# A two-block network on one core: span products from two rounded parts, padding a block ahead, residuals begun early

### Which function is being tuned?

```python
# first network, hybrid layer: attention heads and a grouped-norm SSM branch share one output projection
x = x + gate * (concat(attention, rms_norm(y_ssm)) @ w_out)

# last layer, HGRN2 branch (gla_chunk_scan): per-channel decay
cum   = cumsum(log_f)                              # within a chunk of 128 tokens
decay = exp(cum[t] - cum[s])                       # t >= s
attn  = einsum('td,sd,tsd->ts', q, k, decay)
o     = (q * exp(cum)) @ state + attn @ v

# last layer, DeltaNet branch: inputs
qkv = silu(short_conv(concat(q, k, v)))            # 3x3 taps over a 4x64 grid, 3 taps over the context
q, k = l2_normalize(q), l2_normalize(k)
# ... gated delta recurrence over chunks ...
ox = concat(gated_head_norm(hgrn), gated_head_norm(delta, z))
x = x + gate * (ox @ w_out)
```

### Which lines change?

In the recurrence, log decays and span matrices are rounded into fp32r copies: ScalarE writes the high part of the 128x2048 log decays and a copy of the span matrices between gate blocks, VectorE writes the low part (value minus high part) in place of the log decays. Each span product is then the sum of two fp32r products, high and low part, in the same bank.

In the convolution blocks ScalarE pads two blocks first, and then pads block `o+2` right after block `o` is summed and before its silu; for blocks 10 and 11 it pads at the end of a turn. The roots of the lengths move from turn 9 to turn 8, the decays' exponentials from turn 2 to turn 1.

`residual_begin` issues the first four products of a bank. `ssm_norm` issues it for banks 2 to 7 in place of its `keep_busy` calls; the last head norm, now written out without its two meetings, issues it for banks 3 to 7 between its own products. `residual` then adds the missing four. One meeting is added after the recurrence.

```diff
--- before.py
+++ after.py
@@ -369,7 +369,15 @@
 
     proj_out, added = signal("residual_products"), signal("residual_added")
 
-    def residual(feats, tiles, mod, gate):
+    def residual_begin(feats, tiles, banks):
+
+        for j in banks:
+            tile, c = tiles(j)
+            pe.wait_ge(*has_landed(tile))
+            for k in range(KB // 2):
+                mm(psum[j][:, 0:T], proj(tile)[:, k, c:c + P], feats[:, k, :], start=k == 0, stop=False, skip_group_check=True)
+
+    def residual(feats, tiles, mod, gate, begun=()):
 
         base = uses["residual"]
         uses["residual"] += KB
@@ -379,8 +387,10 @@
                 tile, c = tiles(j)
                 if j == 0 or tiles(j - 1)[0] != tile:
                     pe.wait_ge(*has_landed(tile))
-                product(psum[j][:, 0:T], [(proj(tile)[:, k, c:c + P], feats[:, k, :])
-                                          for k in range(KB)]).then_inc(proj_out, 1)
+                for k in range(KB // 2 if j in begun else 0, KB):
+                    ins = mm(psum[j][:, 0:T], proj(tile)[:, k, c:c + P], feats[:, k, :], start=k == 0, stop=k == KB - 1,
+                             skip_group_check=j in begun)
+                ins.then_inc(proj_out, 1)
 
         def on_dve():
             for j in range(KB):
@@ -1412,6 +1422,9 @@
     rs = in_qkv(2 * T).rearrange("p (g t) -> p g t", g=2)
     y_normed = signal("y_normed")
 
+    def hyo_tiles(j):
+        return START["hyo"] + j // TB, (j % TB) * P
+
     def ssm_norm():
         q0, s0, r0 = rooted(2, 2, 2)
 
@@ -1424,11 +1437,11 @@
                 act.activation(rs[:, g, :], psum[g][:, 0:T], ACT.Sqrt, bias=eps, scale=1.0 / T).then_inc(std_done, 1)
 
         def on_pe():
+            residual_begin(feats, hyo_tiles, (2,))
             for g in range(2):
-                keep_busy(6)
                 pe.wait_ge(sq_done, q0 + g + 1)
                 product(psum[g][:, 0:T], [(ones, sq[:, 2 * g + k, :]) for k in range(2)]).then_inc(sum_done, 1)
-            keep_busy(12)
+            residual_begin(feats, hyo_tiles, (3, 4, 5, 6, 7))
 
         def on_dve():
             for g in range(2):
@@ -1446,7 +1459,7 @@
     ssm_norm()
     pe.wait_ge(y_normed, 4)
     pe.wait_ge(std_done, uses["roots"])
-    x_added, bank_read = residual(feats, lambda j: (START["hyo"] + j // TB, (j % TB) * P), mods[0], 2)
+    x_added, bank_read = residual(feats, hyo_tiles, mods[0], 2, (2, 3, 4, 5, 6, 7))
 
     take.at = 0
     h = take(KB * T).rearrange("p (k t) -> p k t", k=KB)
@@ -1561,6 +1574,7 @@
     qh = take(4 * T).rearrange("p (j t) -> p j t", j=4)
     vh = take(2 * 512).rearrange("p (n c) -> p n c", n=2)
     kh = take(2 * 1024).rearrange("p (n c) -> p n c", n=2)
+    lf_at = take.at
     lf_buf = take(2 * 1024)
     lf = lf_buf.rearrange("p (n c) -> p n c", n=2)
     Sh = [[take(512) for _ in range(2)] for _ in range(2)]
@@ -1571,6 +1585,10 @@
     kd = [E[d].rearrange("p l t -> p (l t)")[:, 0:512] for d in range(2)]
     vh_c = flat(qh).rearrange("p (n c) -> p n c", n=2)
     kh_c, lf_c = (arena[:, below + n * 2048:below + (n + 1) * 2048].rearrange("p (n c) -> p n c", n=2) for n in range(2))
+
+    lf_low, spans_r, lf_high = (nc.alloc_sbuf_tensor_at(name, [P, 2048], F32R, offset=BELOW + 4 * at)[:, :] for name, at in (
+        ("log_decays_low", lf_at), ("spans_rounded", below), ("log_decays_high", below + 2048)))
+    lf_split = Signal(decays_out, 8)
     eth = [tiny(4) for _ in range(2)]
     gate_out, v_copied, gate_ln = signal("gate_products"), signal("gate_v_copied"), signal("gate_ln")
     gate_diff, gate_key, gate_min = signal("gate_diff"), signal("gate_keys"), signal("gate_min")
@@ -1783,6 +1801,11 @@
                 qgz_act(o)
                 if o in (4, 6):
                     state_act(5 if o == 4 else 6)
+                if o == 7:
+                    act.wait_ge(gate_diff, 8)
+                    act.copy(lf_high, lf_buf).then_inc(lf_split.sem, 1)
+                if o == 8:
+                    act.copy(spans_r, par[:, AT["spanF"][0]:AT["spanF"][0] + 2048]).then_inc(lf_split.sem, 1)
 
         def on_dve():
             for c in range(2, 6):
@@ -1808,6 +1831,8 @@
             keys_dve(6)
             state_dve(5)
             state_dve(6)
+            dve.wait_ge(*lf_split(1))
+            dve.tensor_tensor(lf_low, lf_buf, lf_high, SUB).then_inc(V.sem, V.one())
 
         on_pe()
         on_act()
@@ -1843,11 +1868,12 @@
                 ins = pe.transpose(b[0][:, d * P:(d + 1) * P], kh[:, n, d * 512 + h * P:d * 512 + (h + 1) * P], ident)
             ins.then_inc(k_turned, 1)
             for d in range(2):
-                f = lf[:, n, d * 512 + h * P:d * 512 + (h + 1) * P]
+                at = n * 1024 + d * 512 + h * P
                 for half in range(2):
                     if d:
                         pe.wait_ge(span_exp, 4 * unit + half + 1)
-                    mm(b[1 + half], f, spans[d][:, half * 512:(half + 1) * 512]).then_inc(span_out, 1)
+                    span = spans_r[:, d * 1024 + half * 512:d * 1024 + (half + 1) * 512]
+                    product(b[1 + half], [(part[:, at:at + P], span) for part in (lf_high, lf_low)]).then_inc(span_out, 1)
 
         def act_keys(unit):
             n, h, u, cols, b = place(unit)
@@ -2056,17 +2082,7 @@
 
         return squares, roots, sums, spread, invert, outputs
 
-    def head_gate(o, gate, weight, out_, take):
-        sq, rs = take(4 * T), take(4 * T)
-        squares, roots, sums, spread, invert, outputs = head_gate_parts(o, gate, weight, out_, sq, rs, (0, 1, 2))
-        meet()
-        squares()
-        roots()
-        sums()
-        spread()
-        invert()
-        outputs()
-        meet()
+    meet()
 
     meet()
 
@@ -2252,21 +2268,26 @@
 
             gates_begin_act()
             hg_squares()
+            act.wait_ge(padded, 4)
             hg_roots()
-            act.wait_ge(padded, 4)
+            padding(0)
+            padding(1)
             for o in range(DN_BLOCKS):
                 dst = parts(o)[2]
-                if o >= 9:
-                    copying(o - 1)
-                padding(o)
-                if o == 2:
+                if o == 1:
                     gates_end_act()
                 act.wait_ge(dn_sum, o + 1)
+                if o + 2 < DN_BLOCKS and o not in (8, 9):
+                    padding(o + 2)
                 act.activation(dst, dst, ACT.Silu).then_inc(dn_silu, 1)
                 if o < 8:
                     squares_act(o)
-                if o == 9:
+                if o == 8:
                     length_roots_act()
+                if o >= 9:
+                    copying(o - 1)
+                if o in (8, 9):
+                    padding(o + 2)
             copying(11)
 
         def on_dve():
@@ -2539,9 +2560,25 @@
             recur(step)
     meet()
     take.at = mark0 + 4 * T
-    head_gate(od, zs2, "dn_norm", od, take)
     out2 = START["out2"]
-    x_added, bank_read = residual(feats, lambda j: (out2, j * P) if j < TB else (out2 + 1, (j - TB) * P), mods[2], 2)
+
+    def out2_tiles(j):
+        return out2 + j // TB, (j % TB) * P
+
+    sq_dn, rs_dn = take(4 * T), take(4 * T)
+    dn_squares, dn_roots, dn_sums_pe, dn_spread, dn_invert, dn_outputs = head_gate_parts(od, zs2, "dn_norm", od, sq_dn, rs_dn,
+                                                                                       (0, 1, 2))
+    dn_squares()
+    dn_roots()
+    residual_begin(feats, out2_tiles, (3,))
+    dn_sums_pe()
+    residual_begin(feats, out2_tiles, (4, 5))
+    dn_spread()
+    residual_begin(feats, out2_tiles, (6, 7))
+    dn_invert()
+    dn_outputs()
+    pe.wait_ge(gated, 4)
+    x_added, bank_read = residual(feats, out2_tiles, mods[2], 2, (3, 4, 5, 6, 7))
 
 
 
@@ -2621,7 +2658,7 @@
     y_put, side_out, side_high, side_clear = (Signal(xs_turned, 5), Signal(xs_copied, 5), Signal(state_out, 6),
                                               Signal(xw_done, 6))
     numbered, tokens_turned, tokens_copied = Signal(cb_out, 4), Signal(cb_done, 8), Signal(m_done, 8)
-    group_known, perm_known, ranked, put_ready = (Signal(decays_out, 8), Signal(decays_exp, 8), Signal(ce_out, 4),
+    group_known, perm_known, ranked, put_ready = (Signal(decays_out, 10), Signal(decays_exp, 8), Signal(ce_out, 4),
                                                   Signal(ce_exp, 4))
     back_out, back_copied, gates_known, slot_gates_out = (Signal(ce_done, 4), Signal(y_out, 2), Signal(y_done, 9),
                                                           Signal(wend_done, 1))
```

### What does the profiler show before the change?

One profiled execution on the slowest core, in us unless ns is written; L12 is line 12 of the kernel. 1 busy time (PEld: TensorE's weight loads), 2 busy tenths in 40 slices (PEclk: granted clock), 3 DMA queues, 4 the chain that ended last, 5 costly groups with the idle time before them and its releaser, 6 DMA issues. The chain is left out here.

```text
span 1956.4 us, 23994 instructions
## 1 busy us (share of the span) xinstructions
PE 1800.4 (92%) x9830; PEld 1500.7 (77%) x9830; DVE 1207.1 (62%) x1871; ACT 590.0 (30%) x722; POOL 108.1 (6%) x252
## 2 busy tenths in 40 slices
PE   7999898999999999999998798797989899989996
PEld 2667587999888799989885564597888788878885
DVE  1465835999655498972124766666672554387884
ACT  1121213333200233335242222200001443376672
POOL 0210000111100000000002300000000000000000
PEclk9897999999899899998899988899898799999999
DMA  9762005888554567750041001000000454398981
GB/s 402 258 264 87 1 1 196 320 322 316 230 224 176 204 244 274 277 203 1 1 194 65 1 1 65 1 1 1 1 1 0 172 191 154 130 360 327 343 344 65
DMA packets 39553, 313.90 MB, mean 160 GB/s; under 512 B 4384, under 2 KB 4384, under 8 KB 20896
## 3 DMA queue, kind: packets, MB, share of 16 engines
q1 hardware_dynamic: 20736, 243.35, 31.9%
q0 software_dynamic: 18720, 69.21, 9.8%
HBM read 311.50 MB, written 1.05 MB: 160 GB/s over the span
## 5 line engine op out<-in xcount | busy, mean ns | idle before, releaser
L151 PE MATMUL bank<-arena,ring 128*128 128x256 f32 (+2 forms) x1520 | 387.9, 417 | 13.1 <-PEq L224 4.8
L151 PEld LDWEIGHTS bank<-arena,ring 128*128 128x128 f32 x1520 | 290.7, 197 | 99.3 <-issue 52.2
L151 PE MATMUL bank<-arena 128*128 128x128 f32 (+5 forms) x2132 | 292.4, 300 | 42.1 <-DVE arena L1928 12.3
L151 PEld LDWEIGHTS bank<-arena 128*128 128x128 f32 (+3 forms) x2132 | 256.6, 194 | 66.2 <-DVE arena L1928 13.9
L151 PE MATMUL bank<-ffn_in_parts,gate_up_high 128*128 128x512 f32 x704 | 248.4, 395 | 0.0
L2781 DVE TENSOR_TENSOR expert_low<-ring,expert_high 128x2048 fp32r<-128x2048 f32 x96 | 215.5, 2288 | 46.8 <-ACT expert_high L2777 46.8
L151 PE MATMUL bank<-ffn_in_parts,ring_low 128*128 128x256 f32 x704 | 197.4, 280 | 0.0
L2777 ACT CAST expert_high<-ring 128x2048 fp32r<-128x2048 f32 x96 | 178.5, 1911 | 61.3 <-PE bank L151 58.5
L442 DVE SCALAR_TENSOR_TENSOR arena<-arena,silu_c 128x1024 f32<-128x1024 f32 x126 | 156.2, 1280 | 6.3 <-DMA arena<-back 6.2
L151 PE MATMUL bank<-par,arena 128*128 128x1 f32 (+6 forms) x856 | 147.3, 312 | 9.8 <-ACTq L224 2.9
L151 PEld LDWEIGHTS bank<-ffn_in_parts,gate_up_high 128*128 128x128 f32 x704 | 132.2, 188 | 28.2 <-issue 0.5
(11 more groups left out here) (306 smaller groups left out, 2342.6 us busy)
## 6 DMA issues: line engine op xcount, KB each, us to landing
ring<-stream SPq DMA_DIRECT2D x43, 3072.0 KB, 10.9
ring<-moe SPq DMA_DIRECT2D x96, 1024.0 KB, 4.9
arena<-back POOLq DMA_DIRECT2D x128, 512.0 KB, 5.0
par<-params SPq DMA_DIRECT2D x1, 2818.0 KB, 17.7
ring<-stream SPq DMA_DIRECT2D x1, 2048.0 KB, 25.2
x<-xin SPq DMA_DIRECT2D x1, 1024.0 KB, 5.1
arena<-ctx SPq DMA_DIRECT2D x1, 1024.0 KB, 7.1
arena<-ctx POOLq DMA_DIRECT2D x1, 1024.0 KB, 5.2
```

The lines of the kernel that those rows point to most:

```text
L151: return pe.matmul(out_, lhsT, rhs, start=start, stop=stop, **kw)
```

### How long did it take before?

| | |
|---|---|
| median of three runs | 1962.96 us (1960.19 to 1966.13) |
| the profiled execution's own time | 1958.42 us |
| its span | 1956.4 us |
| mean granted TensorE clock | 0.942 of full speed |
| hybrid layer's norm and residual | 265.4 to 301.9 us of the span |
| gates in front of the recurrence, up to the meeting | to 1039.4 |
| recurrence | 1039.5 to 1133.1 |
| convolution blocks with the turned keys | 1133.1 to 1246.9 |
| last head norm and residual | 1472.6 to 1512.3 |

### What was predicted before the run?

TensorE, busy for 92% of the span, was taken to bound the kernel. Terms 4.9 + 4.5 + 6.7 + 7.4 = 23.5 us, taken from 1962.96, gave 1939 us, range 1931 to 1948.

### What happened to the run time?

Faster: a run takes 0.88% less time than it did.

| | before | after |
|---|---|---|
| median of the runs beside each other (four each) | 1962.86 us | 1945.48 us |
| lowest to highest | 1960.19 to 1966.13 | 1943.31 to 1946.80 |
| ratio, 95% interval | | 0.9912 [0.9899, 0.9925] |
| profiled execution, span | 1956.4 us | 1943.1 us |
| mean granted TensorE clock | 0.942 | 0.940 |

The change makes the kernel faster by 17.4 us (14.7 to 19.8 by the interval). The forecast was 1939, a gain of 23.5; the measured time lies 6.5 us above it and inside the range of 1931 to 1948. In a second series of five runs the same kernel gave 0.9891 [0.9871, 0.9910], which is 21.4 us by the ratio and 17.9 by the medians.

What follows compares the result with a forecast made beforehand.

Steps and rivals of the forecast that it cites:

- A: Recurrence, span products as two fp32r products: 4.9 us won, between 1.5 and 7.8.
- the pivot: Steady recurrence: span products are last by 0.71 us, which is what each of six periods can win.
- the collision: Recurrence: VectorE's scaling runs 0.71 us more beside GpSimd's, giving 0.3 us back per period.
- the milder price: Recurrence: overlap of VectorE's and GpSimd's scaling costs about 0.4 us per overlapped us, not a whole-instruction lock.
- cold recurrence: Rival, recurrence: TensorE rests more and falls to half clock, periods 2.1 us longer, total 1954 us; chance 0.04.
- B: Convolution blocks, padding ahead: 4.5 us won, between 1.3 and 8.7.
- the replay: End of the convolution stage, recomputed step by step at full clock: block 11 begins 8.7 us earlier.
- clock and queues take B: Rival, convolution stage: TensorE cold from the first turn to product 11, gain only 1.3 us, total 1943; chance 0.16.
- the prediction's own sign: Convolution stage: block 11 no more than 2 us earlier in its stage would show the prediction wrong.
- the lower price: Convolution stage: a cold TensorE stretch costs about 1.9 us, against about 3.7 if cold from the first turn.
- C: First residual, 48 records issued in place of dummy records: 6.7 us won, TensorE without a gap.
- D: Last residual begun at ScalarE's square: 7.4 us won, at worst 5.5 if the clock falls at the sums.

Runs made afterwards that it cites:

- mended kernel: Changed kernel plus unread products in TensorE's convolution-stage waits and two small silus that load the table early; 1936.58 us, 0.9865 of the kernel before.
- only_b: Kernel before with only the convolution padding moved a block ahead; ratio 0.9973 to the kernel before.
- fill_a: Changed kernel plus unread products in TensorE's two longest waits of a recurrence period; 0.9886 of the kernel before.
- pool_a: Changed kernel with GpSimd's scaling of the second direction held back until VectorE has scaled the first; 0.9860 of the kernel before.
- after_again: Changed kernel run again with no edit; 0.9891 of the kernel before.
- only_a: Kernel before with only the recurrence's two-part fp32r span products; ratio 0.9986 to the kernel before.
- only_c: Kernel before with only the first residual begun early; ratio 0.9973 to the kernel before.
- only_d: Kernel before with only the last residual begun early, two meetings removed and one added; ratio 0.9965 to the kernel before.
- pool_before: Kernel before, float32 span products kept, with GpSimd's second direction held back until VectorE has scaled the first; ratio 0.9984 to the kernel before.
- order_b: Changed kernel with GpSimd held back, recurrence output fills, small silus, and lengths moved behind the last convolution products with new fills; 1920.66 us, 0.9781 of the kernel before.

### Why was the prediction right, and where its sum was off?

**A, the pivot.** Right: 0.23 us from record to record, and TensorE no longer last. The 1.6 us of work that left each unit were worth less than the 0.71 us by which the span products had been last. Two small terms stand against it: the scalings beside GpSimd went from 1.11 to 1.47 (0.36 where 0.3 was put), and the sixteen level records take 2.05 where they took 1.95 (0.10): their first weight load began at 1086.44, with the first product at 1086.45, where before it began 0.43 ahead (1085.39 for 1085.82). That gives 0.71 - 0.36 - 0.10 = 0.25 a period, and the periods differ by 0.26, for the forecast 0.4, so that 10.17 lies just above the 9.7 to 10.1 that the prediction named; the test without the collision, 0.43 back, shows the larger term. The prediction's 0.4 us per overlapped us was some 0.5. By the Trainium skill, SBUF — State Buffer, "SBUF: two separate sides" (whoever starts first holds the shared port pair for a whole instruction) a period would, by the prediction's estimate, have gained 0.15: the 0.26 measured lies between that and the milder price.

**A, the term that was left out.** "Against: the longest rest, 1.6 us, does not grow, and the clock was 1.00 over it" was the ground for giving a cold recurrence 0.04. The longest rest did not grow (1.57), but a second one did, from 0.48 to 0.84 before the second level products, two of 0.28 were added, and TensorE's work between them shrank. The clock fell twice in seven units, at 0.7 and 1.3 us each, not throughout at 2.1. With the rests filled it did not fall. So the rival was right in kind and wrong in size. It was not new either: the old recurrence met one fall in three of its five profiled executions, at 1.7 us each, and the prediction compared with one that had none.

The 3.3 us that A's stretch lacks (92.0 for a forecast 88.7) add up so: 0.8 in the periods without a fall (0.26 for 0.4, six times); 1.6 for the two falls, 1.9 less the 0.3 that came back in the period of 9.88; 0.2 in the second unit, which came 2.3 us earlier after the stage's start (12.8 for 15.1) where the sum has 2.5; and 0.6 behind the last period, where nothing offsets the longer step beside GpSimd and the added meeting costs 0.2. The six periods together took 62.7 us, before 62.6. What A won in this execution it won in the first unit.

**B, the mechanism.** Right in order and durations: block 11 at 90.6 in the mended kernel for 90.4 in the replay, the two waits 2.49 and 2.68 for 2.8. VectorE ran without a gap only up to block 5, not 7: it waited 0.99, 1.49 and 1.94 us before blocks 6, 7 and 8, since TensorE's products pace it there (one every 7.3 to 7.8 us), and that cost nothing. The whole kernel's profile lies at the price of the rival "clock and queues take B", which left B 1.3 us: two cold stretches, from the first turn on, and block 11 won 0.9. By the prediction's own sign (no more than 2 us) B failed here; B alone, with 6.7 us won at block 11, did not. Against the replay block 11 came 7.7 us late. In after's rows: product 9 began 1.4 late, of which the table load's wait is 1.21; the turn and sums 1.8; product 10 2.8; the turn and spreads before product 11 1.6. Together 7.6. So the 4.5 in the sum, two falls "at a little over the lower price", was a choice between prices by which executions differ: with the order of B and no fill for it the stage took 108.7, 110.5, 112.1, 114.4 and 115.0 us (in only_b, fill_a, pool_a, after and after_again). That B alone gave 5.3, near the 4.5, is in part luck.

**B, the table load.** One step failed outright: "ScalarE pads block o+2 as soon as block o is summed", taken as free for TensorE. Before, the load of silu's table stood directly ahead of the wait that silu had, in 9.94 us of idle time; with the padding in between, it stands behind the wait, and TensorE waits 1.21 us for it before the length sums. The prediction counted the later load, before block 9's silu, and not this one.

**B, what follows the last block.** "What follows the last block is unchanged" looks wrong by 1.5 us: from block 11 to the end of the stage 16.3 us for 14.8. The last turn and its spreads were at half clock in both (3.62 us for the spreads). The difference is the sixteen records behind them, the turned keys, timeline of TensorE, before and after:

```profile
1244.00 1.97 PE L2322 MATMUL bank<-par,arena 128*128 128x128 f32 x16 [0.78 <-DVE arena L2176]
```

```profile
1233.25 3.67 PE L2343 MATMUL bank<-par,arena 128*128 128x128 f32 x16 [0.78 <-DVE arena L2192]
```

It isn't B's: in only_a, only_c, only_d and pool_before, which keep the old stage, these records took 3.67 or 3.68 too. Before's profile was the exception, and the sentence holds. With fills the part took 12.7.

**C.** Right but for the clock at its start: 5.0 us of 6.7 here. The first sixteen records, eight of the residual and the eight of the sums of squares, take 5.24 us, where they took 3.56 in the one execution that began at full clock (order_b), and that one gave all 6.7. In before's profile nearly all records ahead of the residual were at full clock; in the four others with the old stretch (only_a, only_b, only_d and pool_before) a part of them was not, and it took 37.4 to 37.8.

**D.** Right in each row: 31.3 us for a forecast 31.5, no wait before the banks were through, no cold start.

**The sum.** With each part alone, by the ratios, A came 2.2, C 1.4 and D 0.5 us under their terms and B 0.8 over, together 20.2 for 23.5. In the whole kernel's profile C and D carry the result: they give 12.6 of the 13.6 us in the touched stretches, A 1.6, B a loss of 0.6. The remaining distance to the medians' 17.4 is mostly that before's profiled execution lay 4.4 us under the median, which the prediction had set aside rightly: its first residual, its recurrence and its turned keys met the lower clock less than others did. What stays open is why B alone met one fall of the clock up to block 11 and the whole kernel two, with the same waits; the trace doesn't show what sets the moment of a fall, and the untouched inverse stage also moves by up to 3.5 us between executions.

### What carries over to other kernels?

Cutting the work of the engine that is last is worth only the time by which it is last, and then the next engine's own collisions start to count: in the steady period here the shorter span products alone gave 0.26 us and the end of the GpSimd overlap alone 0.09, both together 0.69 (10.43 to 9.74). When an edit turns one long wait of TensorE into several short ones, price the clock for each and for what follows them, and fill the short ones with products that nobody reads: the fills and the table load together took 11 to 12 us out of the stage (114.4 and 115.0 to 103.3), the reordering alone 5.1. Don't take one profiled execution of the kernel before as its level where the clock moves: here one stretch of it was 1.2 us and another 1.7 us under what most others showed. When an instruction is moved in front of an activation, look at where its table load lands, and follow a reordering to the end of its stage.

### What did the runs show of the hardware that was not expected?

- In these kernels a table load was issued ahead of the wait of its activation where nothing else stood between, and behind the wait where a copy did: it began at 1141.25, 11 us ahead of the silu, in the timeline before the change, and at 1143.12, behind the padding, after it. The next activation began 1.29 us after the load did (1143.12 to 1144.41). The Trainium skill, ScalarE: Activation LUTs, "What ACT_TABLE_LOAD costs", puts 1.28 us on the load and 1.38 more on a drain; these rows agree on the first and show nothing of the second.
- TensorE's clock fell to its lower level in loops whose longest wait was 1.6 us: one time or none in each execution of the old loop (waits of 1.59 and 0.48 in a period of 10.43), two or three times in the new one (1.57, 0.84 and two of 0.28, with less work between them). With the first two waits filled it stayed at the higher level, 1.00 for 0.97 over 55 us.
- Seven VectorE operations of 128x64 took 1.03 us alone, 1.11 and 1.47 with more and more of them beside GpSimd's, and 1.81 and 1.93 wholly beside them (the first units of before and after), while seven copies from a bank under a mask took 2.38 both beside GpSimd (after, from 1087.64) and apart from it (before, from 1048.70).
